# Last expert pair summed by products with weighted marks, and the pool projection taken tile by tile of tokens

## The chip, the cores and the metric

The kernel runs on one core of one Trainium2 chip. The metric is device microseconds for one execution, the median of three runs. The core's engines are TensorE (PE, with PEld for its weight loads), VectorE (DVE), ScalarE (ACT), GpSimd (POOL) and SyncE (SP), which issues most DMAs.

## What is computed

A two-layer transformer on 512 tokens of width 1024. Each layer mixes tokens (latent attention in layer 0, multi-scale pooling in layer 1, cross-attention on a memory of 256 rows in both), projects, adds, and then adds a mixture of 32 experts of which each token takes 2. What the change touches is the end of the experts and what comes next:

```python
x = x + jnp.concatenate([mix, xa], axis=-1) @ w_o[i]
x = x + hierarchical_moe(rmsnorm(x, g_ffn[i]), ...)
# inside hierarchical_moe
for e in range(N_EXPERTS):
    a = jax.nn.silu(t @ w_gate[e]) * (t @ w_up[e])
    y = y + comb[:, e:e + 1] * (a @ w_down[e])
# layer 1 starts with
h = rmsnorm(x, g_mix[1]);  z = h @ w_in_pool[0]      # 1024 x 1024
# and after layer 1
return rmsnorm(x, g_final)
```

## The kernel before

Tokens lie in four tiles of 128 (`NT = 4`), the width in eight slices (`KD = 8`). Every engine has its program written out by hand and runs it in that order; semaphores tie them. All matmuls that must be exact use float32, or two float32r parts (a rounded high part and the rest, "hi" and "lo"): hi x hi, hi x lo and lo x hi, 192 products of 128x512 for the pool projection.

**Experts** (`experts(l)` on each engine). The 32 experts go in 16 pairs, 64 token slots to an expert. Pair i: GpSimd gathers its 128 rows, TensorE turns them, multiplies with gate and up, turns the hidden rows, multiplies with down; ScalarE and VectorE copy the 128x1024 result into `YS` (lines 878 and 1202); GpSimd scatters it by an indirect DMA into `expert_rows` in DRAM (line 578). Each pair reads 6 MB of weights on SP's queue, three pairs ahead.

**Behind the last pair.** GpSimd waits until all 16 scatters have landed and raises `moe_done`. SP then loads the scattered rows (line 423, eight DMAs of 512 KB, two for each token tile), and VectorE adds each tile with its two routing weights (line 1232, two instructions of 128x1024 for each tile). In layer 1 the final norm of a tile follows (lines 975, 979, 984; ScalarE's squares and root at 677 and 680) and SP stores it.

**Between the layers.** SP loads the 4 MB of the pool projection's weights behind the last pair's (line 395). ScalarE rounds them to `weights_hi` slice by slice (line 712), VectorE takes the rest, `w_pool_lo` (line 1019): six slices before it adds rows, two behind the tokens. Once all tiles are normed (line 987), TensorE turns the tokens slice by slice (line 1512), ScalarE and VectorE split them (lines 707 and 1010), and TensorE projects (line 1533). GpSimd builds the pooling bands in this time (lines 537 to 546) and then the low parts of the output weights (line 631); VectorE finishes the bands (lines 1448 to 1455) before it copies the first projected tile (lines 1460, 1461). Banks 2 to 5 take the projection in turn.

Of the kernel before, what the change touches and what calls it, by code (L numbers as in the profile page):

```python
# [29 lines left out]
def program(nc, x, mem, positions, g_mix, w_in_mla, g_q_lat, w_uq, g_kv_lat, w_ukv, w_in_pool, w_pool_mix,  # L30
# [32 lines left out]
    with ExitStack() as ctx:  # L63
# [87 lines left out]
        TOK_HI = over("HT", 0, "tokens_hi", [P, KD, S], F32R)  # L151
        TOK_LO = over("T", 0, "tokens_lo", [P, KD, S], F32R)
        MIX_HI = over("XN", 0, "mixed_hi", [P, KD, S], F32R)
        MIX_LO = [over("WE", 2 * RB, "mixed_lo", [P, KD, S], F32R), TOK_LO]
# [67 lines left out]
        YL = [view(HT, 0, 2, D), view(HT, 2 * D, 2, D), view(T, 0, 2, D), view(T, 2 * D, 2, D)]  # L222
# [19 lines left out]
        FIRST_ROWS = view(T, 4096, D)  # L242
        PM = view(T, 1600, 2 * NT, E)
# [40 lines left out]

        def mix_bank(l, n):
            if l == 0:
                return (4, 7)[n] if n < 2 else 3
            return (0, 1, 6, 7)[n % 4]
# [22 lines left out]
        def _(sp):  # L311
# [7 lines left out]
            sp.dma_start(w_mkv.rearrange("p k n -> p (k n)"), feat(w_mem_kv)).then_inc(sem("w_mkv_in"), 16)  # L319
# [12 lines left out]
            for l in range(2):  # L332
                sp.dma_start(slot_dram[l].rearrange("(p n) a -> p (n a)", p=P), INV).then_inc(sem("slot_cleared"), 16)
# [9 lines left out]
            for l in range(2):  # L343
# [48 lines left out]
                if l == 0:  # L392

                    sp.wait_ge(sem("gu_full"), PAIRS - 2)
                    sp.dma_start(w_pool.rearrange("p k n -> p (k n)"), feat(w_in_pool[0]))\
                        .then_inc(sem("w_pool_in"), 16)

                sp.wait_ge(sem("extra_ready"), l + 1)
# [21 lines left out]
                sp.wait_ge(sem("moe_done"), l + 1)  # L420
                for t in range(NT):
                    for j in range(2):
                        sp.dma_start(YL[t][:, j, :], y_dram[l][j * S + t * P:j * S + (t + 1) * P, :])\  # L423
                            .then_inc(sem(f"rows_in_{t}"), 16)
                if l == 0:

                    sp.wait_ge(sem("gu_full"), PAIRS)
                    load_out(sp, 1)
                    sp.wait_ge(sem("y_full"), PAIRS - 2)
# [9 lines left out]
        def _(pool):  # L439
# [28 lines left out]
            link(pool.memset(kr_tok, 0.0))  # L468

# [33 lines left out]
            pool.tensor_copy(kr_tok[:, :, 0:ROPE], kr).then_inc(sem("kr_ready"), 1)  # L503
            pool.tensor_copy(kr_tok[:, :, NOPE:NOPE + HALF], kr[:, :, HALF:]).then_inc(sem("kr_ready"), 1)
            pool.tensor_copy(kr_tok[:, :, NOPE + HALF:QKD], kr[:, :, 0:HALF]).then_inc(sem("kr_ready"), 1)

            pool.wait_ge(sem("w_qkv_in"), 32)
# [17 lines left out]
            for l in range(2):  # L525
                g = GN[:, 3 + l, :].rearrange("p (k a) -> p k a", a=1)
                pool.tensor_tensor(WR[:, l], WR[:, l], wide(g, P, KD, NR), ALU.mult).then_inc(sem("wr_ready"), 1)
# [20 lines left out]
            for l in range(2):  # L548
# [25 lines left out]
                def scatter(i):  # L574
                    g, b = PAIRS * l + i, i % 2
                    pool.wait_ge(sem("ys_act"), g + 1)
# [8 lines left out]
                for i in range(PAIRS):  # L585
                    if i + 4 < PAIRS:
                        gather(i + 4)
                    scatter(i)
                for b in range(2):
                    pool.wait_ge(sem(f"scattered_{b}"), 16 * (PAIRS // 2) * (l + 1))  # L590
                pool.wait_ge(sem("extra_ready"), l + 1)
                rounds = pool.value_load(extra[0:1, 0:1], min_val=0, max_val=ROUNDS - 1)  # L592
                with pool.If(rounds > 0):  # L593
                    pool.wait_ge(sem("slot_cleared"), 16 * 2)
# [40 lines left out]

        def turn_bank(m, k):

            return (0, 1, 6, 7)[k % 4] if m == 1 else k % 2
# [21 lines left out]
        def rows_of(n):  # L660
            return rows2 if n in (2, 4) else XN

        @block.scalar
        def _(act):
            def norm_squares(n):

                src = norm_source(n)
                for t in range(NORM_TILES[n]):
                    wait_tile(act, n, t)
# [3 lines left out]
                    if t == 0 and n in (2, 4):  # L673
# [4 lines left out]
                        .then_inc(sem("squares"), 1)  # L678
                    act.wait_ge(sem("var"), TILES[n] + t + 1)
# [7 lines left out]
            def norm_turned(n):  # L687

                if n == 3:
# [1355 lines left out]
```

## Time and profile before

| what | value |
|---|---|
| median of three runs | 952.39 us (952.29 to 954.34) |
| the profiled execution's own time | 951.11 us |
| its span | 949.4 us |
| granted TensorE clock, mean over the span | 0.964 |
| busy: PE / DVE / ACT / POOL | 782.4 / 308.7 / 242.9 / 138.7 us |
| DMA | 258.29 MB, mean 272 GB/s |

### The profile page before, as it was taken

To read this page: it belongs to the slowest core of one execution; us is meant where nothing else is said; L and a number is where in the kernel's file an instruction comes from. 1 tells how busy PE (TensorE), PEld (TensorE's weight loads), DVE (VectorE), ACT (ScalarE), POOL (GpSimd) and SP (SyncE) were. 2 spreads that over 40 slices of the span, in tenths; PEclk is the share of its full clock that TensorE was granted. 3 is DMA by queue.
4 is the path that set the end of the run, shared out by engine and by line. 5 is a ranking of instruction groups with operands and counts; after the bars stand their busy time and mean duration, and the time that the engine had idled before them with its cause. 6 is when DMAs were issued, how large, how long until landed. Compare 5 with 4: busy or idle time off the path is not lost. (4 is left out here: it accounts for less than half of the span.)

```text
span 949.4 us, 12000 instructions
## 1 busy us (share of the span) xinstructions
PE 782.4 (82%) x4884; PEld 513.5 (54%) x4884; DVE 308.7 (33%) x599; ACT 242.9 (26%) x534; POOL 138.7 (15%) x166
## 2 busy tenths in 40 slices
PE   4998989899999997777770798899899997777850
PEld 3676445578765554443430687488655553444420
DVE  4146676913521111101017814513521111111106
ACT  4245666602211111101015404502211111111102
POOL 4010010400121111110005400200121110100000
PEclk9999999999999999999995799999999999999995
DMA  9800000075799999999987300185799999999926
GB/s 330 288 1 1 0 1 1 1 287 223 280 361 419 419 419 420 420 419 421 421 362 286 107 1 1 37 369 215 310 342 421 419 421 419 419 420 421 413 110 260
DMA packets 53049, 258.29 MB, mean 272 GB/s; under 512 B 13922, under 2 KB 14978, under 8 KB 27904
## 3 DMA queue, kind: packets, MB, share of 16 engines
q1 hardware_dynamic: 43808, 241.18, 62.5%
q0 software_dynamic: 9184, 16.31, 4.9%
q8 instruction: 41, 0.67, 0.3%
q14 instruction: 16, 0.13, 0.0%
HBM read 250.51 MB, written 23.20 MB: 288 GB/s over the span
## 5 line engine op out<-in xcount | busy, mean ns | idle before, releaser
L1644 PE MATMUL bank<-WE,T 128*64 128x256 f32 x1408 | 158.4, 380 | 25.1 <-DMA WE<-in_w_expert_up_dram 12.5
L1644 PEld LDWEIGHTS bank<-WE,T 128*64 128x64 f32 x1408 | 105.2, 137 | 84.2 <-issue 24.5
L1195 DVE TENSOR_TENSOR T<-bank,T 128x256 f32<-128x256 f32 x32 | 13.6, 424 | 246.3 <-ACT T L864 246.2
L1657 PE MATMUL bank<-WE,T 128*64 128x512 f32 x352 | 80.4, 598 | 15.5 <-ACT T L871 13.7
L578 POOL DMA_INDIRECT expert_rows<-T,SIDX x32 | 32.1, 1003 | 394.3 <-DVE T L1202 394.3
L1644 PE MATMUL bank<-WIN,T 128*64 128x256 f32 x640 | 72.4, 381 | 17.1 <-DMA WIN<-in_w_expert_gate_dram 9.0
L864 ACT ACTIVATE T<-bank 128x256 f32<-128x256 f32 x32 | 12.3, 384 | 249.6 <-PE bank L1644 249.6
L1644 PEld LDWEIGHTS bank<-WIN,T 128*64 128x64 f32 x640 | 47.5, 137 | 45.6 <-issue 16.4
L1202 DVE COPY T<-bank 128x512 f32<-128x512 f32 x32 | 22.1, 691 | 137.7 <-PE bank L1657 137.7
L1657 PEld LDWEIGHTS bank<-WE,T 128*64 128x64 f32 x352 | 25.0, 136 | 55.7 <-issue 38.2
L878 ACT ACTIVATE T<-bank 128x512 f32<-128x512 f32 x32 | 19.1, 597 | 134.0 <-PE bank L1657 134.0
L1573 PE MATMUL bank<-w_out_hi,mixed_hi 128*128 128x512 f32 x128 | 51.0, 399 | 0.9 <-POOL w_out_lo L631 0.9
L1512 PE MATMUL bank<-ident,XN 128*128 128x128 f32 x80 | 17.5, 370 | 41.4 <-DVE XN L987 31.2
L1573 PE MATMUL bank<-w_out_lo,mixed_hi 128*128 128x512 f32 x128 | 49.9, 390 | 0.0
L1657 PE MATMUL bank<-XN,T 128*64 128x512 f32 x160 | 39.9, 643 | 10.4 <-issue 7.5
L1512 PEld LDWEIGHTS bank<-ident,XN 128*128 128x128 f32 x80 | 13.6, 206 | 45.9 <-DVE XN L987 33.8
L1533 PE MATMUL bank<-WIN,HT 128*128 128x416 f32 (+1 forms) x128 | 36.3, 446 | 0.0
L1638 PEld LDWEIGHTS bank<-ident,HT 128*128 128x128 f32 x240 | 29.0, 194 | 10.8 <-issue 10.8
L1638 PE MATMUL bank<-ident,HT 128*128 128x128 f32 x240 | 34.7, 288 | 0.0
L569 POOL DMA_INDIRECT HT<-xn_rows,GIDX x30 | 30.7, 1024 | 26.6 <-DVE GIDX L1141 18.1
L1852 PE MATMUL bank<-T,WE 96*128 96x512 f32 (+3 forms) x96 | 32.0, 454 | 0.0
L631 POOL TENSOR_TENSOR w_out_lo<-WE,w_out_hi 128x1024 fp32r<-128x1024 f32 x8 | 20.7, 2603 | 75.9 <-ACT w_out_hi L721 75.9
(290 smaller groups left out, 1228.8 us busy)
## 6 DMA issues: line engine op xcount, KB each, us to landing
WE<-in_w_expert_gate_dram SPq DMA_DIRECT2D x44, 1024.0 KB, 23.9
WE<-in_w_expert_up_dram SPq DMA_DIRECT2D x44, 1024.0 KB, 22.8
WE<-in_w_expert_down_dram SPq DMA_DIRECT2D x44, 1024.0 KB, 23.1
WIN<-in_w_expert_gate_dram SPq DMA_DIRECT2D x20, 1024.0 KB, 24.4
WIN<-in_w_expert_up_dram SPq DMA_DIRECT2D x20, 1024.0 KB, 23.1
XN<-in_w_expert_down_dram SPq DMA_DIRECT2D x20, 1024.0 KB, 22.8
WE<-in_w_o_dram SPq DMA_DIRECT2D x4, 2048.0 KB, 24.2
xn_rows<-HT SPq DMA_DIRECT2D x8, 512.0 KB, 2.8
```

The costliest lines, as they stand in the source:

```text
L569: pool.indirect_dma_start(out=XG[:, b, :], out_offset=None, in_=xn_dram[l], in_offset=bass.IndirectOffsetOnAxis(ap=GIDX[:, i:i + 1], axis= ...
L578: pool.indirect_dma_start(out=y_dram[l], out_offset=bass.IndirectOffsetOnAxis(ap=SIDX[:, i:i + 1], axis=0), in_=YS[:, b, :], in_offset=Non ...
L631: pool.tensor_tensor(OUT_LO[1][:, j, k, :], w_out[1][:, j, k, :], out_hi(1, j)[:, k, :].bitcast(F32), ALU.subtract).then_inc(sem("w_out_lo ...
L878: act.activation(YS[:, i % 2, 0:D // 2], bank(6), ACT.Copy).then_inc(sem("ys_act"), 1)
L1202: dve.tensor_copy(YS[:, i % 2, D // 2:], bank(7)).then_inc(sem("ys_dve"), 1)
L1512: ins = pe.transpose(bank(turn_bank(int(n == 3), k))[:, t * P:(t + 1) * P], XN[:, t, k:D:KD], ident[:, :])
L1533: ins = pe.matmul(bank(banks_of(t, j))[:, 0:b - a], tokens[:, k, t * P:(t + 1) * P], w[:, k, a:b], start=(k == 0 and m == 0), stop=(k == K ...
L1573: ins = pe.matmul(bank(2 + t), a[:, k, t * P:(t + 1) * P], w, start=(i == 0 and m == 0), stop=(i == KD - 1 and m == 2))
L1638: yield pe.transpose(bank(k // 4)[:, (k % 4) * P:(k % 4 + 1) * P], XG[:, b, k:D:KD], ident[:, :])
L1644: ins = pe.matmul(out_[half(e), :], XGT[:, b, k, half(e)], units[e][:, k * FE:(k + 1) * FE], start=(k == 0), stop=(k == KD - 1))
L1657: ins = pe.matmul(bank(6 + j)[half(e), :], AT[:, k, half(e)], units[e][:, k * D + j * 512:k * D + (j + 1) * 512], start=(k == 0), stop=(k ...
L1852: pe.matmul(bank(b)[:, at:at + width], qT[e][0:QKD, t * P:(t + 1) * P], kT[e][0:QKD, 0:width], start=True, stop=False)
```

## The change

1. **Empty rows.** `expert_rows` of both layers is filled with zeros at the start: GpSimd clears 1024 columns of `T`, and SP sends two DMAs of 4 MB from it. The copies that later write over these columns wait for them.
2. **Last pair.** Its rows are not scattered. In the router VectorE makes marks `LAST` for it (token x slot, weighted, six more instructions); TensorE turns them in pair 0, ScalarE copies them to `HOT`, and TensorE's pair 1 waits for that copy. Behind pair 15 eight float32 products of 128x512 (`HOT` x `YS`) give the sum for each token tile in PSUM, which VectorE adds to `X` in halves.
3. **Scattered rows** of pairs 0 to 14 are loaded as soon as they have landed, into other places (`YL`), behind all the pool weights, which now come as two DMAs. VectorE adds those of token tiles 0 and 1 between its hidden product and its `YS` copy of pair 15, tiles 2 and 3 later.
4. **Pool projection** by token tiles: a tile of `X` (not normed) is turned, split and multiplied; the next tile's turning sits in the middle of a tile's products. The norm's factor is applied when the projected tile is copied out. GpSimd takes the low part of five of the eight weight slices (`LATE`), VectorE of three. ScalarE rounds slices 0 to 3 ahead and 4 to 7 behind token tile 0.
5. GpSimd's band matrices come behind its five slices.

```diff
@@ SP
+            sp.wait_ge(sem("constants"), 4)
+            for l in range(2):
+                z = zeros.rearrange("p (a n) -> p a n", a=1).to_broadcast([P, 2 * NT, D])
+                sp.dma_start(y_dram[l].rearrange("(a p) n -> p a n", p=P), z).then_inc(sem("cleared"), 16)
...
+                for b in range(2):
+                    sp.wait_ge(sem(f"scattered_{b}"), 16 * SCATTERED[b] * (l + 1))
+                for t in range(NT):
+                    for j in range(2):
+                        sp.dma_start(YL[l][t][:, j, :], y_dram[l][j * S + t * P:j * S + (t + 1) * P, :])\
+                            .then_inc(sem(f"rows_in_{t}"), 16)
@@ GpSimd
+                    for k in range(LATE):
+                        pool.wait_ge(sem("w_hi"), KD + k + 1)
+                        pool.tensor_tensor(POOL_LO[:, k, :], w_pool[:, k, :], W_HI[:, k, :].bitcast(F32), ALU.subtract)\
+                            .then_inc(sem("w_out_lo"), 1)
                     pool.wait_ge(sem("moe_done"), 1)
+                    pool.wait_ge(sem("y_full"), PAIRS)
                     band_matrices()
@@ ScalarE, norm_squares
+                    if n == 3 and t == 1:
+                        for k in range(KD // 2, KD):
+                            split(k)
...
+                    if n == 3:
+                        for b in range(2):
+                            act.wait_ge(sem("tok_T"), 2 * KD + 2 * t + b + 1)
+                            for k in range(4 * b, 4 * b + 4):
+                                ins = act.activation(TOK_HI[:, t, k, :], bank(b, 4, P)[:, k % 4, :], ACT.Copy,
+                                                     scale=GN[:, 2, k:k + 1])
+                            ins.then_inc(sem("tok_hi"), 1)
@@ VectorE, experts
                 for i in range(PAIRS):
                     hidden(i)
                     if i + 1 < PAIRS:
                         rows_turned(i + 1)
+                    else:
+                        scattered_rows(0)
+                        scattered_rows(1)
                     rows_out(i)
...
+                last_rows(0)
                 for t in range(NT):
+                    if 2 <= t + 1 < NT:
+                        scattered_rows(t + 1)
+                    if l == 0:
+                        turned(t)
+                    else:
+                        norm_tile(5, t)
+                    if t + 1 < NT:
+                        last_rows(t + 1)
+                    if l == 0:
+                        norm_tile(3, t)
+                        if t == 1:
+                            for k in range(LATE, KD):
+                                split(k, KD + k + 1, w_pool, POOL_LO)
@@ TensorE
+                for t in range(NT):
+                    for j in range(2):
+                        pe.matmul(bank(COMB_AT[t] + j), HOT[:, t * P:(t + 1) * P], YS[:, (PAIRS - 1) % 2, j * 512:(j + 1) * 512],
+                                  start=True, stop=True).then_inc(sem("combined"), 1)
...
+            def pool_project(t):
+                pe.wait_ge(sem("tok_lo"), KD + 2 * t + 2)
+                if t < 2:
+                    pe.wait_ge(sem("x_moe"), t + 2)
+                elif t == 2:
+                    pe.wait_ge(sem("x_moe"), NT)
+                else:
+                    pe.wait_ge(sem("u_act"), 1)
+                    pe.wait_ge(sem("u_dve"), 2)
```

The order on TensorE between the layers, before; `xn` is raised when a token tile is normed:

```order
L1512 MATMUL bank<-ident,XN 128x128 [waits xn] x4
L1512 MATMUL bank<-ident,XN 128x128 x12
L1512 MATMUL bank<-ident,XN 128x128 [waits tok_lo]
L1512 MATMUL bank<-ident,XN 128x128 x3
L1512 MATMUL bank<-ident,XN 128x128 [waits tok_lo]
```

and now, in the same place (L1831 are the products with `HOT`, L2058 turns a token tile, L2077 projects):

```order
L1831 MATMUL bank<-T 128x512 [waits ys_dve,ys_act]
L1831 MATMUL bank<-T 128x512 x7
L2058 MATMUL bank<-ident,X 128x128 [waits x_moe]
L2058 MATMUL bank<-ident,X 128x128 x7
L2077 MATMUL bank<-weights_hi,tokens_hi 128x512 [waits w_hi,x_moe,tok_lo]
L2077 MATMUL bank<-weights_hi,tokens_lo 128x512
```

All eight products with `HOT` stand ahead of the first turning. The order on VectorE at pair 15, before:

```order
L1190 COPY T<-bank 128x512 [waits xt_full]
L1202 COPY T<-bank 128x512 [waits scattered_0,y_full]
L1195 TENSOR_TENSOR T<-bank,T 128x256 [waits sg_ready]
L1202 COPY T<-bank 128x512 [waits scattered_1,y_full]
L1211 TENSOR_LOAD extra [waits extra_ready]
```

and now, from the last pair's hidden product (L1247) on:

```order
L1247 TENSOR_TENSOR T<-bank,T 128x256 [waits sg_ready]
L1259 SCALAR_TENSOR_TENSOR X<-XN,wtok,X 128x1024 [waits rows_in_0]
L1259 SCALAR_TENSOR_TENSOR X<-XN,wtok,X 128x1024 [waits dve_step]
L1259 SCALAR_TENSOR_TENSOR X<-WE,wtok,X 128x1024 [waits rows_in_1,dve_step]
L1259 SCALAR_TENSOR_TENSOR X<-WE,wtok,X 128x1024 [waits dve_step]
L1254 COPY T<-bank 128x512 [waits scattered_1,y_full,dve_step]
```

The copy of the last pair's rows (L1254) now stands behind four sums of scattered rows. The order on VectorE ahead of its first copy of a projected tile, before:

```order
L1010 SCALAR_TENSOR_TENSOR tokens_lo<-bank,GN,tokens_hi 128x512 [waits tok_hi] x8
L1019 TENSOR_TENSOR w_pool_lo<-WE,weights_hi 128x1024 [waits w_hi] x2
L1448 RECIPROCAL T<-T 128x64 [waits band_sums]
L1450 SCALAR_TENSOR_TENSOR T<-T 128x16 [waits dve_step]
L1450 SCALAR_TENSOR_TENSOR T<-T 128x16 x3
L1455 SCALAR_TENSOR_TENSOR T<-ident,T 128x128 [waits bands_ready]
```

and now, from the low part of the last token tile (L1050) on, the copies (L1549, L1550) being behind the eight instructions at L1542:

```order
L1050 SCALAR_TENSOR_TENSOR tokens_lo<-bank,GN,tokens_hi 128x128 [waits tok_hi]
L1050 SCALAR_TENSOR_TENSOR tokens_lo<-bank,GN,tokens_hi 128x128 x3
L1014 TENSOR_SCALAR stat<-stat 128x1 [waits squares]
L1018 RECIPROCAL stat<-stat 128x1 [waits root]
L1535 RECIPROCAL T<-T 128x64 [waits band_sums]
L1537 SCALAR_TENSOR_TENSOR T<-T 128x16 [waits dve_step]
L1537 SCALAR_TENSOR_TENSOR T<-T 128x16 x3
```

The bands now wait for the last token tile, where they waited for the first projection's operands.

## Rows read from the trace of the kernel before

**Rows 1.** Chain that ended last: start us, us, what.

```profile
924.37 4.49 DMA HT<-expert_rows
928.88 1.29 DVE X L1232
...
945.05 1.28 DVE XN L984
```

**Rows 2.** TensorE in time: start, us, instructions; in brackets idle before and releaser.

```profile
493.23 3.65 PE L1657 MATMUL bank<-WE,T 128*64 128x512 f32 x16 [0.47 <-ACT T L871]
...
526.76 5.89 PE L1512 MATMUL bank<-ident,XN 128*128 128x128 f32 x29 [0.99 <-DVE XN L987]
532.41 0.48 PE L1533 MATMUL bank<-weights_hi,tokens_hi 128*128 128x512 f32 x1
...
577.63 0.39 PE L1533 MATMUL bank<-weights_hi,tokens_lo 128*128 128x512 f32 x1
```

**Rows 3.** Stretches: PE, PEld, DVE, ACT, POOL busy, then clock, DMA share, GB/s.

```profile
500.00:502.00 2.00, 0.00 (x0) 0.00 (x0) 0.00 (x0) 0.00 (x0) 0.00 (x0) 0.80 0.25 94
530.00:532.00 2.00, 2.00 (x12) 2.00 (x11) 1.79 (x3) 1.67 (x3) 0.00 (x0) 0.52 0.01 3
920.00:922.00 2.00, 0.00 (x0) 0.00 (x0) 0.00 (x0) 0.00 (x0) 0.91 (x1) 0.76 0.23 86
```

**Rows 4.** VectorE and ScalarE between the layers.

```profile
534.31 4.55 DVE L1019 TENSOR_TENSOR w_pool_lo<-WE,weights_hi 128x1024 fp32r<-128x1024 f32 x2
539.36 4.25 DVE L1450 SCALAR_TENSOR_TENSOR T<-T 128x16 f32<-128x16 f32 x4
543.64 3.33 DVE L1455 SCALAR_TENSOR_TENSOR T<-ident,T 128x128 f32<-128x128 f32 x8
502.85 7.68 ACT L712 ACTIVATE weights_hi<-WE 128x1024 fp32r<-128x1024 f32 x8 [5.32 <-DMA WE<-in_w_in_pool_dram]
531.54 1.98 ACT L707 ACTIVATE tokens_hi<-bank,GN 128x512 fp32r<-128x512 f32 x3 [0.17 <-PE bank L1512]
```

**Rows 5.** GpSimd, low parts of output weights: together with VectorE, then alone.

```profile
534.56 11.31 POOL L631 TENSOR_TENSOR w_out_lo<-WE,w_out_hi 128x1024 fp32r<-128x1024 f32 x4 [15.62 <-ACT w_out_hi L721]
581.24 2.35 POOL L631 TENSOR_TENSOR w_out_lo<-WE,w_out_hi 128x1024 fp32r<-128x1024 f32 x1 [35.38 <-ACT w_out_hi L721]
```

**Rows 6.** DMA issues, 482 to 485 and 903 to 906: count, us to landing.

```profile
expert_rows<-T,SIDX POOLq DMA_INDIRECT x1, 14.3
...
expert_rows<-T,SIDX POOLq DMA_INDIRECT x1, 7.8
```

**Rows 7.** GpSimd's issues of pair 14's scatter in both layers.

```profile
483.06 0.98 POOL L578 DMA_INDIRECT expert_rows<-T,SIDX  x1 [14.71 <-DVE T L1202]
904.66 0.98 POOL L578 DMA_INDIRECT expert_rows<-T,SIDX  x1 [14.68 <-DVE T L1202]
```

**Rows 8.** Groups of TensorE in layer 0's router: float32 products, then eight turnings.

```profile
L1601 PE MATMUL bank<-HT,T 128*128 128x512 f32 x16 | 7.1, 599 | 0.2 <-DVE T L1122 0.2
L1618 PE MATMUL bank<-ident,T 128*128 128x128 f32 x8 | 1.2, 288 | 0.4 <-DVE T L1134 0.4
```

**Rows 9.** The end of layer 1: ScalarE's first square, VectorE around it.

```profile
918.48 0.69 DVE L1202 COPY T<-bank 128x512 f32<-128x512 f32 x1 [4.74 <-PE bank L1657]
935.77 2.60 DVE L1232 SCALAR_TENSOR_TENSOR X<-T,wtok,X 128x1024 f32<-128x1024 f32 x2
...
940.11 2.60 DVE L1232 SCALAR_TENSOR_TENSOR X<-T,wtok,X 128x1024 f32<-128x1024 f32 x2
931.51 1.06 ACT L677 ACTIVATE XN<-X 128x1024 f32<-128x1024 f32 x1 [12.44 <-DVE X L1232]
```

**Rows 10.** Start: SP's last early issue, first copy over the zeros' source, stores of rows.

```profile
43.15 0.91 SPq L333 DMA_DIRECT2D slot_table<-SIDX  x2
81.68 0.60 ACT L736 ACTIVATE T<-bank 128x512 f32<-128x512 f32 x1 [2.67 <-PE bank L1799]
xn_rows<-HT SPq DMA_DIRECT2D x8, 512.0 KB, 2.8
```

More of the change, by code:

```diff
@@ L468, in _ @@
             link(pool.memset(kr_tok, 0.0))
+            link(pool.memset(zeros, 0.0))
             pool.memset(stat[:, 48:49], 0.0).then_inc(sem("constants"), 1)
@@ L701, in norm_turned @@
                         .then_inc(sem("hT_act"), 1)
-            def turned(m, gain_of=None):
-                for k in range(KD):
-                    act.wait_ge(sem("tok_T"), KD * 2 + k + 1)
-                    g = 1.0 if gain_of is None else GN[:, gain_of, k:k + 1]
-                    act.activation(TOK_HI[:, k, :], bank(turn_bank(m, k)), ACT.Copy, scale=g).then_inc(sem("tok_hi"), 1)
             def split(k):
-                act.wait_ge(sem("w_pool_in"), 16)
+                act.wait_ge(sem("w_pool_in" if k < KD // 2 else "w_pool_late_in"), 16)
                 act.activation(W_HI[:, k, :], w_pool[:, k, :], ACT.Copy).then_inc(sem("w_hi"), 1)
@@ L1240, in experts, with late_step @@
-                norm_tile(2 * l + 3, NT - 1)
+                    after = [2]
+                    def late_step(ins):
+                        after[0] += 1
+                        ins.then_inc(sem(f"x_dve_{l}"), 1)
+                        dve.wait_ge(sem(f"x_dve_{l}"), dve.snap(3 * PAIRS * rounds + after[0]))
+                    late = small[:, 0:2 * NT]
+                    late_step(dve.tensor_scalar(small[:, 8:8 + 2 * NT], slot_pos[:, :], float(S * PAIRS), -float(S * PAIRS),
+                                                ALU.is_ge, ALU.mult))
@@ new lines, in experts @@
+                    late_step(dve.tensor_tensor(late, slot_pos[:, :], small[:, 8:8 + 2 * NT], ALU.add))
+                    late_step(dve.scalar_tensor_tensor(out=late, in0=late, scalar=float(SLOTS * PAIRS),
+                                                       in1=wtok[:, :, :].rearrange("p j t -> p (j t)"), op0=ALU.is_ge,
+                                                       op1=ALU.mult))
+                    dve.wait_ge(sem(f"x_weights_{l}"), dve.snap(16 * 6 * PAIRS * rounds + 16 * (PAIR + 2 * NT)))
@@ new lines, in experts, with last_rows @@
+                    for t in range(NT):
+                        for j in range(2):
+                            late_step(dve.scalar_tensor_tensor(out=X[:, t, :], in0=YX[t][:, j, :],
+                                                               scalar=late[:, j * NT + t:j * NT + t + 1], in1=X[:, t, :],
+                                                               op0=ALU.mult, op1=ALU.add))
+                    dve.sem_inc(sem("settled"), 1)
+                def last_rows(t):
+                    for j in range(2):
+                        dve.wait_ge(sem("combined"), 2 * NT * l + 2 * t + j + 1)
+                        part = X[:, t, j * 512:(j + 1) * 512]
+                        ins = dve.tensor_tensor(part, bank(COMB_AT[t] + j), part, ALU.add)
+                    ins.then_inc(sem("x_moe"), 1)
@@ L1442, in _ @@
             experts(0)
-            turned(1, 2)
-            for k in range(KD - 2, KD):
-                split(k, KD + k + 1, w_pool, POOL_LO)
             dve.wait_ge(sem("band_sums"), 1)
@@ L1963, in _ @@
+            turn_tokens(0)
+            for t in range(NT):
+                pool_project(t)
             pe.wait_ge(sem("u_act"), NT)
```

240 lines of the change are left out of this document (145 added, 95 removed).

## The prediction

> **What bounds the kernel now.** The page comes first: TensorE is busy for most of the span, and in the experts the weights' DMA is. The change leaves the experts' 16 pairs alone but for a few instructions, so I read the two places behind the last pair. The chain that ended last says what the end waits for: scatter, load of the scattered rows (4.49 us), then VectorE alone from 928.88 to 946.33 [rows 1]. TensorE in time shows the other place: the last pair's products end at 496.88 and the projection starts at 532.41, 35.5 us in which it only turns tokens, and ends at 578.0 [rows 2]. There the length is set by VectorE's and ScalarE's programs, in their written order, and by when the pool weights and the scattered rows land. TensorE's granted clock falls in these gaps to 0.50, the 1.2 GHz level: 4.3 us after its last work once (the 0.80 of the stretch 500 to 502), 2.6 us after it at the end of layer 1 (0.76 of 920 to 922). It came back some 5.1 us into the dense turning that starts at 526.76 [rows 2, 3].
>
> **Between the layers, step by step (times of the trace).** *Rows.* ScalarE's first rounding starts at 502.85, released by the pool weights' DMA [rows 4]. The scattered rows stand behind these weights on SP's queue. Pair 14's scatter was issued at 483.06 and took 14.3 us, so they can be asked for from 497.4 [rows 6, 7]. By the queue, token tile 0's 1 MB follows in 2.5 us (6 MB of a pair take about 15, the step from one scatter to the next [rows 7]), at 505.4, tile 1's at 507.9. If the queue is no bar it is 497.4 + 4.9 = 502.3 (the 4.49 us load and its issue [rows 1]).
>
> *Four sums ahead of the last copy.* 2.6 us a tile [rows 9], 5.2 in all. GpSimd now takes low parts of 2.35 us at this time; beside VectorE four took 11.31 instead of 9.4, and VectorE's two took 4.55 where one is some 1.2 (a sum of that size 1.29) [rows 1, 4, 5]. They took turns. GpSimd starts its first slice at about 499 (first half of the weights, one rounding of 0.96), so the third ends at 506.1 and a fourth comes between: 0.75 + 2.35 = 3.1 us. The Trainium skill ("SBUF — State Buffer", "Who interferes with whom") says that a VectorE instruction with two SBUF inputs and a GpSimd one that reads SBUF exclude each other for the whole instruction. The trace agrees (2.35 + 1.2 + 1.0 = 4.55), and by free sharing the sum would be 3.1 us less; that speaks against this change. With the copy (0.7) `YS` is ready at 505.4 + 5.2 + 3.1 + 0.7 = 514.4, although pair 15's products end at 496.9. Bounds: 508 and 515.
>
> *Products.* Eight float32 products took 7.13 us at full clock [rows 8]. After 17 us of idleness the clock is low: 5.1 us of them at half speed, so 9.7 us, to 524.1; all eight stand ahead of the first turning. Turning a tile is 1.16 us at full clock [rows 8].
>
> *First token tile.* ScalarE's high part is now eight 128x128 copies with a scale. None is in the trace. 128x512 with a scale takes 0.65 each [rows 4]; a quarter of that (0.16) is below, 0.65 above. I take 0.3, between the two but nearer the small end, as most of a copy is its length: 2.6 us from the fourth turning (524.7), 527.3. VectorE's last four low parts 0.9, the two adds of token tile 1 (the bank must be free) 1.3: the projection starts at 529.5, 2.9 us sooner than before.
>
> *Its end.* ScalarE rounds slices 4 to 7 only behind token tile 0's root: 0.4 + 3.9 = 533.8, then the square 1.25, eight high parts 2.6, 537.7. VectorE: low parts 0.9, adds 1.3, factor 0.6, then its three weight slices at 1.22, 544.2. TensorE needs the last of them and nine products more (0.227 each): tile 0 done at 546.3. Before, at 578.0 - 3 x 10.9 = 545.4. **+0.9.**
>
> *Turnings.* Before, all stood ahead of the projection. Two of the later three now lie in tiles 1 and 2: **+2.3.**
>
> *Token tile 3* must have the first projected tile copied out of banks 6 and 7. TensorE gets there at 546.3 + 24.1 = 570.4. VectorE's copies stand behind the bands, and the bands behind token tile 3's low part. That tile is turned by 563; high part 565, low 566, factor 566.6; bands. They took 8.1 us from 538.8 to 546.9 beside GpSimd's low parts [rows 4, 5], which ScalarE now releases at the same moment; alone I make it 3 (bound). Then 0.8 for the copies: 570.4 to 575.5, a stall of 0 to 5.1, I take **+3.0.** Sum between the layers **+6.2.**
>
> **At the end of layer 1.** Pair 14's scatter: 904.66 + 7.8 = 912.5 [rows 6, 7]; first rows at 917.4, second at 919.9; sums to 922.6 and the copy to 923.3, where it now starts at 918.48 [rows 9]. The clock has fallen 2.6 us behind TensorE's end by then. Two products at half speed 3.6, an add behind them 0.7: 927.7. Token tile 0's square, table load, root and factor took 4.3 (931.51 to 935.8), now with nothing beside them: 932.1. Then three adds of a tile at 1.3, two tiles with sums and norm at 4.34 (935.77 to 940.11), and the last square and norm uncovered, 3.1: 947.7 against 946.33 [rows 1, 9]. **+1.4.** What is saved, the scatter and its wait (10.4 us from 918.48 to 928.88), is spent on the late copy (4.8), products (4.4), ScalarE's uncovered squares and table load, and adds.
>
> **Costed at nothing.** The six instructions of marks (about 2.3 us) lie in VectorE's idle time of layer 0's router, 4 us ahead of the row table; four turnings and a copy in pair 0 delay TensorE by about 1.2 us where the weights of later pairs are queued 20 us deep, and the DMA sets the pace. If that cover is gone it is 2.4 us. The zeros: 8 MB from 44.1, needed at 81.68 [rows 10]. At the pace of the weights (6 MB in 15 us) they end at 64. At one 512 KB store in 2.8 us after another they end at 89, and cost 7. I take 0.
>
> The sum is +7.6 us on an execution of 951.11, 1.3 under the median of 952.39; on the median 960.0, and I round down to 959.5.
>
> **Rivals.** *A. As summed*, 959.5, its own range 955 to 962: 0.40. *B. The clock falls again*, in TensorE's waits in token tile 0 (524 to 529, and some 5 us for VectorE's slices), and its first 5 us after each run at half speed: +1.4 on the path through ScalarE and +2.5 on the products behind. For it: falls after 2.6 and 4.3 us [rows 3]; against it: products stand between. 963.5: 0.18. *C. Zeros late*, 966: 0.05. *D. Scattered rows early* (the faster one): the rows aren't held by the weights or by GpSimd, so that `YS` is ready at 508 (-6.2) and at 919.2 at the end, where the clock is still high (-4.1 and -1.8). It gives 947.5 and decides when 9.5 of these 12 us come. For it: from 500 to 502 the DMA is busy for a quarter only [rows 3]; against it: ScalarE really waited until 502.85, and the rows use the same sixteen. 0.24. *E. Nothing to be measured*: copies of 0.16 and no stall at token tile 3, so -5.3, 954: 0.13. I don't see how the change could fail to do what it says.
>
> **Numbers.** The range leaves out C's top and half of D's low end: 948 to 966. 0.2% (1.9 us) is about what a measurement of this kernel can tell from no change. Slower: A, B, C, 0.63; same 0.13; faster 0.24.
>
> **What would show it.** In the profile after: VectorE's last copy of layer 0 at 513 to 515, not at 497; the eight products taking 9 to 10 us at clock 0.5 at first; projection from 529 with a hole before 544; a second hole before token tile 3, released by VectorE's copy; the projection's end 5 to 7 us later; the last copy of layer 1 some 5 us behind ScalarE's. I am wrong if the rows land much sooner than the weights let me think, if 128-wide copies are much cheaper, or if GpSimd and VectorE pass each other freely.

## The result: slower by 1.9%, not by 0.8%

The changed kernel takes 970.45 us (median of four runs, 967.53 to 972.49), the kernel before, in runs beside it, 953.16. The ratio is 1.019, with a 95% interval of 1.0171 to 1.0209. The forecast was 959.5 us with a range of 948 to 966: slower was right, the size was not, and the time lies outside the range.

The profiled execution took 972.49 us (span 970.8), 21.4 us of span more than before's 949.4. I cut both traces at the same four places. In the changed kernel these rows are (ScalarE's last copy of layer 0, SP's load of `g_ffn` behind the pool layer's projection, ScalarE's last copy of layer 1, VectorE's last operation; start, us, instruction):

```profile
500.29 0.60 ACT L913 ACTIVATE T<-bank 128x512 f32<-128x512 f32 x1 [3.77 <-PE bank L1738]
613.69 0.35 SPq L370 DMA_DIRECT2D T<-in_g_ffn_dram  x1
937.28 0.60 ACT L913 ACTIVATE T<-bank 128x512 f32<-128x512 f32 x1 [3.78 <-PE bank L1738]
966.43 1.28 DVE L1027 SCALAR_TENSOR_TENSOR XN<-X,stat,MKV 128x1024 f32<-128x1024 f32 x1
```

Before they stand at 496.93, 594.95, 918.48 and 945.05 (the last two in [rows 1, 9], the first two here):

```profile
496.93 0.60 ACT L878 ACTIVATE T<-bank 128x512 f32<-128x512 f32 x1 [3.75 <-PE bank L1657]
594.95 0.35 SPq L352 DMA_DIRECT2D T<-in_g_ffn_dram  x1
```

| stretch | before | after | difference |
|---|---|---|---|
| up to the last copy of layer 0 | 496.9 | 500.3 | +3.4 |
| **between the layers** | 98.0 | 113.4 | **+15.4** |
| layer 1 up to its last copy | 323.5 | 323.6 | +0.1 |
| from there to the last result | 27.9 | 30.4 | +2.6 |

**Up to the last copy.** Of the 3.4 us, 2.3 are there at layer 0's router, and 1.5 of these come in one place: TensorE's clock stood at 0.50 for longer around 190 us, in a product that the change doesn't touch. The same two microseconds of before, then of the changed kernel (columns as in [rows 3]):

```profile
192.00:194.00 2.00, 1.97 (x13) 1.09 (x15) 0.00 (x0) 0.00 (x0) 0.00 (x0) 1.00 0.00 0
```

```profile
192.00:194.00 2.00, 1.42 (x5) 0.58 (x6) 0.00 (x0) 0.67 (x2) 0.00 (x0) 0.50 0.00 0
```

The eleven experiments on the changed kernel below share this part word for word. In eight of them the last copy starts at 496.1 to 498.1, in three at 499.6 to 500.4, and these three are late in the same place: the output projection behind that product starts at 195.9 to 196.6 there and in the changed kernel, at 194.1 to 194.8 in the eight. So the 3.4 us belong for the most part to that one execution, and what the change costs up to here lies between nothing and 1 us: the median of the eight is 497.2, and three of them start sooner than the kernel before. A stretch is therefore a better measure of an edit than a median of four runs that lie 5 us apart, though a stretch too varies by 1.7 us where one such low clock falls into it (below).

**Between the layers, in order.** VectorE (start, us, instructions, idle before and what ended it):

```profile
508.96 5.01 DVE L1259 SCALAR_TENSOR_TENSOR X<-XN,wtok,X 128x1024 f32<-128x1024 f32 x2 [13.42 <-DMA XN<-expert_rows]
514.00 2.61 DVE L1259 SCALAR_TENSOR_TENSOR X<-WE,wtok,X 128x1024 f32<-128x1024 f32 x2
516.64 0.69 DVE L1254 COPY T<-bank 128x512 f32<-128x512 f32 x1
...
543.86 3.48 DVE L1059 TENSOR_TENSOR w_pool_lo<-WE,weights_hi 128x1024 fp32r<-128x1024 f32 x3
...
571.63 0.43 DVE L1537 SCALAR_TENSOR_TENSOR T<-T 128x16 f32<-128x16 f32 x4
572.10 9.83 DVE L1542 SCALAR_TENSOR_TENSOR T<-ident,T 128x128 f32<-128x128 f32 x8
581.85 0.47 DVE L1549 TENSOR_SCALAR XN<-bank,stat 128x256 f32<-128x256 f32 x1
```

The copy comes 16.4 us behind ScalarE's, and the bands (L1542) hold the copies of the first projected tile for ten. GpSimd, beside the two, first the pool weights' low parts, then the output weights':

```profile
502.65 10.23 POOL L659 TENSOR_TENSOR w_pool_lo<-WE,weights_hi 128x1024 fp32r<-128x1024 f32 x4 [15.32 <-ACT weights_hi L746]
...
571.98 9.63 POOL L667 TENSOR_TENSOR w_out_lo<-WE,w_out_hi 128x1024 fp32r<-128x1024 f32 x4 [28.04 <-ACT w_out_hi L755]
```

TensorE, where [rows 2] showed turnings and one dense projection:

```profile
517.48 10.15 PE L1831 MATMUL bank<-T 128*128 128x512 f32 x16 [17.23 <-DVE T L1254]
527.46 1.05 PE L2058 MATMUL bank<-ident,X 128*128 128x128 f32 x8
532.82 0.47 PE L2077 MATMUL bank<-weights_hi,tokens_hi 128*128 128x512 f32 x1 [4.30 <-issue]
...
545.12 0.50 PE L2085 MATMUL bank<-w_pool_lo,tokens_hi 128*128 128x512 f32 x1 [1.12 <-DVE w_pool_lo L1059]
546.25 0.50 PE L2085 MATMUL bank<-w_pool_lo,tokens_hi 128*128 128x512 f32 x1 [0.63 <-DVE w_pool_lo L1059]
547.39 3.91 PE L2085 MATMUL bank<-w_pool_lo,tokens_hi 128*128 128x512 f32 x9 [0.63 <-DVE w_pool_lo L1059]
...
582.86 0.77 PE L2077 MATMUL bank<-weights_hi,tokens_hi 128*128 128x512 f32 x1 [7.91 <-DVE XN L1550]
...
592.85 3.79 PE L2085 MATMUL bank<-w_pool_lo,tokens_hi 128*128 128x512 f32 x16
```

The projection ends at 596.6 (before 578.0). It has three holes: 4.30 us before it starts, three waits in token tile 0 for VectorE's low parts, and 7.91 us before token tile 3. Behind each the clock is low (last columns: clock, DMA share, GB/s):

```profile
534.00:536.00 2.00, 2.00 (x6) 1.52 (x6) 1.97 (x2) 2.00 (x3) 1.96 (x1) 0.50 0.33 117
548.00:550.00 2.00, 2.00 (x6) 1.56 (x5) 1.82 (x2) 0.00 (x0) 0.00 (x0) 0.50 0.00 0
584.00:586.00 2.00, 2.00 (x7) 1.54 (x6) 0.28 (x1) 0.00 (x0) 0.00 (x0) 0.50 0.00 0
```

**The end of layer 1.** VectorE from the sums of token tile 1 to the first norm, then ScalarE:

```profile
940.08 2.60 DVE L1259 SCALAR_TENSOR_TENSOR X<-WIN,wtok,X 128x1024 f32<-128x1024 f32 x2 [1.43 <-DMA WIN<-expert_rows]
942.72 0.69 DVE L1254 COPY T<-bank 128x512 f32<-128x512 f32 x1
945.64 0.69 DVE L1312 TENSOR_TENSOR X<-bank,X 128x512 f32<-128x512 f32 x1 [2.23 <-PE bank L1831]
...
949.09 0.15 DVE L1014 TENSOR_SCALAR stat<-stat 128x1 f32<-128x1 f32 x1 [1.21 <-ACT XN L712]
950.61 0.17 DVE L1018 RECIPROCAL stat<-stat 128x1 f32<-128x1 f32 x1 [1.36 <-ACT stat L725]
```

```profile
949.08 1.28 ACT L725 ACT_TABLE_LOAD   x1
```

The copy stands 5.4 us behind ScalarE's, the first add waits 2.23 us for its product, and VectorE waits 1.21 and 1.36 us for a square and for a table. Before, VectorE had two more sums of scattered rows to do beside them [rows 1, 9]. From there on a token tile takes 5.65 us (952.01 to 957.66) where it took 4.34 [rows 9]: 1.3 us for the two adds from the banks.

### The profile page after: what moved, and what is told of

Its sections match the earlier page's. It is cut to its first block, busy times and chain, and to the rows that moved or that the text cites. A ratio compares the mean times of both kernels' runs of the same rounds, so it can differ in the third digit from the quotient of the medians.

```text
span 970.8 us, 12183 instructions
## 1 busy us (share of the span) xinstructions
PE 805.3 (83%) x4924; PEld 523.7 (54%) x4924; DVE 321.9 (33%) x640; ACT 247.6 (26%) x560; POOL 141.4 (15%) x170
## 4 chain that ended last, share of the span: by engine, by line
PE 53%; DMA 23%; SPq 9%; DVE 9%; ACT 3%; issue 2%; POOL 0%; ACTq 0%; POOLq 0%; DVEq 0%
PE bank L1725 10%; DMA WE<-in_w_expert_up_dram 10%; PE bank L1654 9%; DMA WIN<-in_w_expert_up_dram 9%; SPq L358 8%; PE bank L1738 5%; PE bank L1614 4%; PE bank L2077 3%; PE bank L1950 2%; DMA expert_rows<-T,SIDX 2%; DVE X L1259 2%; PE bank L1682 1%; PE bank L1637 1%; PE bank L1971 1%; PE bank L1831 1%
## 5 line engine op out<-in xcount | busy, mean ns | idle before, releaser
L1247 DVE TENSOR_TENSOR T<-bank,T 128x256 f32<-128x256 f32 x32 | 13.6, 425 | 248.0 <-ACT T L899 247.9
L608 POOL DMA_INDIRECT expert_rows<-T,SIDX x30 | 30.1, 1003 | 366.8 <-DVE T L1254 366.8
L1725 PEld LDWEIGHTS bank<-WIN,T 128*64 128x64 f32 x640 | 47.5, 137 | 45.9 <-issue 16.4
L1254 DVE COPY T<-bank 128x512 f32<-128x512 f32 x32 | 22.1, 692 | 127.6 <-PE bank L1738 127.6
L1654 PE MATMUL bank<-w_out_hi,mixed_lo 128*128 128x512 f32 x128 | 50.0, 391 | 0.0
L1831 PE MATMUL bank<-T 128*128 128x512 f32 x32 | 18.9, 756 | 23.5 <-DVE T L1254 23.5
L2077 PE MATMUL bank<-weights_hi,tokens_hi 128*128 128x512 f32 x64 | 28.1, 438 | 12.2 <-DVE XN L1550 7.9
L712 ACT ACTIVATE HT<-X 128x1024 f32<-128x1024 f32 x12 | 12.6, 1054 | 92.3 <-DVE X L1078 75.8
L1719 PEld LDWEIGHTS bank<-ident,HT 128*128 128x128 f32 x240 | 29.1, 194 | 10.8 <-issue 10.8
## 6 DMA issues: line engine op xcount, KB each, us to landing
expert_rows<-T SPq DMA_DIRECT2D x2, 4096.0 KB, 17.7
```

What stands on the lines that cost most here:

```text
L608: pool.indirect_dma_start(out=y_dram[l], out_offset=bass.IndirectOffsetOnAxis(ap=SIDX[:, i:i + 1], axis=0), in_=YS[:, b, :], in_offset=Non ...
L1254: dve.tensor_copy(YS[:, i % 2, D // 2:], bank(7)).then_inc(sem("ys_dve"), 1)
L1654: ins = pe.matmul(bank(2 + t), a[:, k, t * P:(t + 1) * P], w, start=(i == 0 and m == 0), stop=(i == KD - 1 and m == 2))
L1719: yield pe.transpose(bank(k // 4)[:, (k % 4) * P:(k % 4 + 1) * P], XG[:, b, k:D:KD], ident[:, :])
L1725: ins = pe.matmul(out_[half(e), :], XGT[:, b, k, half(e)], units[e][:, k * FE:(k + 1) * FE], start=(k == 0), stop=(k == KD - 1))
L1831: pe.matmul(bank(COMB_AT[t] + j), HOT[:, t * P:(t + 1) * P], YS[:, (PAIRS - 1) % 2, j * 512:(j + 1) * 512], start=True, stop=True).then_in ...
```

## Experiments

All are edits of the changed kernel but the last. The stretches are cut as above, from the profiled execution of each; the time is the median, the ratio that to the kernel before.

### The copies ahead of the bands

```
+            projected(0)
             dve.wait_ge(sem("band_sums"), 1)
...
-            for t in range(NT):
...
+            for t in range(1, NT):
+                projected(t)
```

`projected(t)` holds the two copies, into `U` and `QC`, of token tile t; behind the wait come the bands.

> The changed kernel with VectorE's two copies of token tile 0 (U and QC, lines 1549 and 1550) ahead of the band work in its order; all else is the same. In the changed kernel's trace the eight band operations stand for 9.83 us ahead of these copies, TensorE waits 7.91 us for them before token tile 3 and then runs for some 5 us at the low clock. Theory (the order on VectorE makes the wait): the wait shrinks to under 1 us, the low clock behind it goes too, and the time falls by 8 to 10.5 us to some 961. Rival (the bands are only late because GpSimd is at work, and what is late next is the bands themselves for the windows' products): the gain is under 4 us, and a wait for the bands shows in front of the windows' products.

959.17 us, ratio 1.0063 (1.0046 to 1.008); between the layers 105.2 us, 8.2 less. VectorE, behind the two copies (568.22 and 568.62):

```profile
569.01 0.54 DVE L1544 RECIPROCAL T<-T 128x64 f32<-128x64 f32 x1
569.59 4.45 DVE L1546 SCALAR_TENSOR_TENSOR T<-T 128x16 f32<-128x16 f32 x4
574.08 5.53 DVE L1551 SCALAR_TENSOR_TENSOR T<-ident,T 128x128 f32<-128x128 f32 x8
```

The bands are still slow, and cost nothing: TensorE passes into token tile 3 without a stall. The theory holds for the wait and for the low clock behind it: where the projection ends, 9.9 us are gained. The stretch shows less, as sixteen products behind the projection met a low clock in this trace; in the changed kernel, before the change and in the experiment with both orders they took 2.00 us. This trace, then that of both orders:

```profile
586.73 3.66 PE L1892 MATMUL bank<-MKV,WE 64*128 64x256 f32 x16 [0.88 <-DVE WE L1556]
```

```profile
577.15 2.00 PE L1891 MATMUL bank<-MKV,WE 64*128 64x256 f32 x16 [0.87 <-DVE WE L1555]
```

The medians differ by 11.3 us, somewhat more than the 8 to 10.5 that I had expected; the low clock around 190 us, which only the changed kernel's trace of the two shows, can be part of that.

### GpSimd's output weights later

```
                     band_matrices()
+                    pool.wait_ge(sem("zp_full"), 2 * NT)
                     for n in range(KD):
```

> The changed kernel with GpSimd's eight subtractions for w_out of layer 1 (line 667) held until the last projected token tile; the order on VectorE stays. Theory (VectorE and GpSimd exclude each other while both read SBUF): the eight band operations fall from 9.83 us to about the 3.33 us they took before the change, TensorE's wait of 7.91 us falls to about 1.4 us, and the time falls by 6 to 9 us. Rival (GpSimd beside it costs nothing; the bands are long by themselves in their new place): the bands stay near 9.8 us and the time stays at 970.

962.03 us, ratio 1.0097 (1.0078 to 1.0116); between the layers 105.3 us. The order on VectorE is unchanged, and the bands are:

```profile
569.34 0.43 DVE L1538 SCALAR_TENSOR_TENSOR T<-T 128x16 f32<-128x16 f32 x4
569.80 1.25 DVE L1543 SCALAR_TENSOR_TENSOR T<-ident,T 128x128 f32<-128x128 f32 x8
```

Eight operations take 1.25 us without GpSimd beside them and 9.83 with it, and TensorE passes into token tile 3 with 0.47 us of idleness. The 7.91 us were therefore made by two things at once, an order and an exclusion, and taking away either ends them. I had expected 3.33 us for the bands, but that row of before lay beside GpSimd too [rows 4, 5]. The sixteen products behind the projection took 3.68 us here as well. The Trainium skill ("SBUF — State Buffer", "Who interferes with whom") has VectorE with two SBUF inputs and GpSimd reading SBUF block each other for whole instructions. The trace agrees: operations of 0.16 us (1.25 for eight) wait behind ones of 2.35 us [rows 5].

### The last copy first

```
-                    else:
-                        scattered_rows(0)
-                        scattered_rows(1)
                     rows_out(i)
...
+                scattered_rows(0)
+                scattered_rows(1)
                 last_rows(0)
```

> The changed kernel with VectorE's copy of the last pair's product (line 1254) ahead of the four sums of scattered rows of token tiles 0 and 1, in both layers. Theory (the products with the marks start late because their copy stands behind sums that wait for a transfer): in layer 0 the copy starts at about 500.5 instead of 516.6, the eight products end before the sums do, and turning token tile 0 starts at about 518.5 instead of 528.5; with some low clock in the wait the gain between the layers is 6 to 10 us; at the end of layer 1 the copy starts 5 us sooner and the last row 1 to 4 us sooner. Together the time falls by 7 to 13 us. Rival (the sums and the scatter of pair 14 decide when token tile 0 is complete, and the projection waits for splits or for the other tiles anyway): under 4 us.

958.9 us, ratio 1.0068 (1.005 to 1.0087); between the layers 104.9 us (8.5 less), the end 27.6 (2.8 less, and what it was before). VectorE, then TensorE:

```profile
498.06 0.69 DVE L1254 COPY T<-bank 128x512 f32<-128x512 f32 x1 [4.75 <-PE bank L1737]
506.78 4.97 DVE L1259 SCALAR_TENSOR_TENSOR X<-XN,wtok,X 128x1024 f32<-128x1024 f32 x2 [8.03 <-DMA XN<-expert_rows]
```

```profile
498.90 7.10 PE L1830 MATMUL bank<-T 128*128 128x512 f32 x16 [0.88 <-DVE T L1254]
515.77 1.97 PE L2057 MATMUL bank<-ident,X 128*128 128x128 f32 x8 [9.77 <-DVE X L1309]
521.64 0.76 PE L2076 MATMUL bank<-weights_hi,tokens_hi 128*128 128x512 f32 x1 [3.90 <-issue]
```

The products now run in the wait for the scattered rows, at full clock (7.10 us). The turning starts at 515.8 instead of 527.5, but at low clock, 1.97 us instead of 1.05: the price of having waited.

### GpSimd's pool weights later

```
+                    pool.wait_ge(sem("ys_dve"), PAIRS)
                     for k in range(LATE):
```

> The changed kernel with GpSimd's five low parts of the pool weights (line 659) held until VectorE's last copy of layer 0. Theory (the four sums are long because GpSimd excludes VectorE): the two sums of token tile 0 fall from 5.01 to about 2.6 us, the last copy comes 2.4 us sooner and the time falls by 1 to 3 us, unless the slices, now at 515 to 528, put off turned token tile 0's low parts. Rival (the sums wait for their transfer, not for GpSimd): the sums stay near 5 us and the time stays within 1 us of 970.

967.37 us, ratio 1.0156 (1.0139 to 1.0173); between the layers 110.5 us, 2.9 less. Token tile 0's sums:

```profile
506.51 2.60 DVE L1260 SCALAR_TENSOR_TENSOR X<-XN,wtok,X 128x1024 f32<-128x1024 f32 x2 [13.23 <-DMA XN<-expert_rows]
```

2.60 us instead of 5.01, so the exclusion costs 2.4 us there, and the transfer sets only the start. The last copy comes 2.6 us sooner, about as expected.

### Both orders, and on from there

Each of the next five adds one edit to the one ahead of it. First, both reorderings of VectorE.

> The changed kernel with both orders on VectorE turned round: the last copy ahead of the four sums (both layers), and the copies of token tile 0 ahead of the bands. Alone the first took 8.5 us from the stretch between the layers and 2.8 us from the end, the second 8.2 us from the stretch between the layers. Theory (two waits that lie one behind the other, each paid for in full): the gains add up, the stretch between the layers falls from 113.4 to about 96.7 us, and the time is 953 +- 2 us, that of the kernel before. Rival (each hides part of the other, as a tile that comes sooner waits longer for GpSimd): the stretch stays over 100 us and the time over 956.

949.16 us, ratio 0.998 (0.9965 to 0.9995); between the layers 95.1, the end 27.6. The gains add up (18.3 us where the two made 16.7). The other 1.6 are no gain of the edits: they are the sixteen products behind the projection, 2.00 us here and 3.66 in the trace with the copies ahead. The median lies under the 951 to 955 that I had given, in twelve runs that spread from 946.8 to 953.56. With these two orders the change no longer makes the kernel slower.

```
+                    pool.wait_ge(sem("x_moe"), 1)
                     for k in range(LATE):
```

> As both orders turned round, and GpSimd's five low parts of the pool weights wait until token tile 0 is complete, so that they lie beside no sum of scattered rows. Theory (GpSimd's work doubles the two sums it meets, 4.97 us against 2.60): the stretch falls by another 2 to 3 us, to about 951. Rival (the low parts, now at about 512 to 524, come late or slow VectorE elsewhere): no gain, 952 to 956.

948.05 us, ratio 0.9951 (0.9934 to 0.9967); between the layers 93.1, 2.0 less. The first two sums take 2.60 us instead of 4.99. The two intervals touch, so the medians alone don't tell this gain.

```
-                    if n == 3 and t == 1:            # ScalarE: slices 4 to 7
+                    if n == 3 and t == 0:
...
-                        if t == 1:                   # VectorE: their low parts
+                        if t == 0:
```

> As the one with the low parts behind the sums, and ScalarE rounds weight slices 4 to 7 ahead of its square of token tile 0, VectorE makes their three low parts behind token tile 0 and not behind tile 1. Theory (TensorE waits 1.13 + 0.63 + 0.63 us for these low parts in token tile 0, and its clock falls to 0.50 behind that wait, some 2 us more): the time falls by 3 to 5 us against the same without it, to 946 to 949. Rival (VectorE's parts now lie ahead of the sums of tile 2 and put these off): within 1.5 us of it.

943.08 us, ratio 0.9911 (0.9896 to 0.9926); between the layers 88.9, 4.1 less. The holes in token tile 0 are gone, and the low clock behind them: the longest hole left inside the projection is one of 1.37 us, ahead of token tile 1, and from 526 to 538 the clock is at 1.00. What is late next shows at once: the three low parts now lie beside GpSimd's, take 8.59 us instead of 3.48, and hold up the rows of tile 2 and with them token tile 1:

```profile
518.27 8.59 DVE L1060 TENSOR_TENSOR w_pool_lo<-WE,weights_hi 128x1024 fp32r<-128x1024 f32 x3
```

```profile
532.96 0.47 PE L2081 MATMUL bank<-weights_hi,tokens_hi 128*128 128x512 f32 x1 [1.37 <-DVE X L1310]
```

```
-                for t in range(NT):
...
+                for t in range(NT if l else 2):
+                    combine(t)
...
+            for n in range(6):
+                combine(2, count=False)      # repeats that nobody reads
             turn_tokens(0)
+            combine(2)
+            combine(3)
```

> As the one with the sooner splits, and in layer 0 TensorE does the products of token tiles 2 and 3 behind the turning of tile 0, and fills the wait ahead of that turning with six repeats of tile 2's pair of products, whose result nobody reads, to stay busy. Theory (the wait for the sums lets the granted clock fall to 0.50 for the turning and the first twelve products of the projection, about 3.3 us): the clock stays at 1.0 there and the time falls by 2.5 to 3.5 us, to 943 to 946. Rival (the repeats last longer than the wait, or the clock comes back no sooner): the turning starts later and the time stays or rises.

944.3 us, ratio 0.991 (0.9895 to 0.9924); between the layers 90.3. No gain. TensorE:

```profile
500.69 13.97 PE L1838 MATMUL bank<-T 128*128 128x512 f32 x32 [0.88 <-DVE T L1255]
515.12 1.16 PE L2067 MATMUL bank<-ident,X 128*128 128x128 f32 x8 [0.46 <-DVE X L1310]
...
536.03 0.49 PE L2086 MATMUL bank<-weights_hi,tokens_hi 128*128 128x512 f32 x1 [3.05 <-DVE X L1310]
```

The repeats do keep the clock up (turning 1.16 us instead of 1.97), and the time so won is spent in front of token tile 1: 3.05 us for VectorE, and a low clock behind it (0.58 in the stretch 536 to 538). My theory missed that VectorE's 8.71 us of low parts were the next bound. The next experiment takes that away.

```
-        LATE = 5
+        LATE = 4
...
-                    for k in range(LATE):     # GpSimd
+                    for k in range(LATE, KD):
...
+                if l == 0:                    # VectorE, behind its last copy
+                    for k in range(LATE):
+                        split(k, KD + k + 1, w_pool, POOL_LO)
...
```

> As the one with busy waits (944.3), with the low parts of the pool weights shared out another way: VectorE makes those of slices 0 to 3 right behind its last copy, where it waits 8 us for the scattered rows, and GpSimd those of slices 4 to 7 behind the sums. Theory (VectorE's three low parts took 8.59 and 8.71 us beside GpSimd's, held up tile 2's rows, made TensorE wait 1.37 and 3.05 us ahead of token tile 1, and its clock fell in that wait): that wait goes, the clock stays at 1.0 through the projection, and the stretch between the layers falls from 90.3 (and 88.9 without the busy waits) to 85 to 87 us, the time to 940 +- 1.5. Rival (TensorE waits for something else in the same place, such as GpSimd's slices): 943 to 945.

937.79 us, ratio 0.9849 (0.9824 to 0.9874), a little under the 938.5 to 941.5 that I had given; between the layers 85.5, as expected. This stretch of its trace, like all from 500 to 552, has the clock at 1.00:

```profile
528.00:532.00 4.00, 4.00 (x19) 3.34 (x18) 1.64 (x2) 0.01 (x1) 2.65 (x7) 1.00 0.53 140
```

### The end of layer 1

To the kernel with the sooner splits:

```
             experts(1)
+            act.activation(SG[:, 0:1], ident[:, 0:1], ACT.Sqrt)
             norm_squares(5)
...
+                    if t + 1 < NT:
+                        last_rows(t + 1)
                     if l == 1:
                         norm_tile(5, t)
```

> As the one with the sooner splits (943.1), and at the end of layer 1 ScalarE takes one square root of a constant ahead of its squares, so that its table is loaded in the wait, and VectorE adds the products of the next token tile ahead of the norm of this one. Theory (VectorE waits 1.21 us for the square of token tile 0 and 1.36 us for the table, with nothing else to do): the end falls from 27.6 to about 25 us, the time by 2 to 3 us to 940.5 +- 1. Rival (the adds wait for TensorE's products, or each norm now comes 1.3 us later): within 1 us of 943.

939.62 us, ratio 0.9862 (0.9838 to 0.9886); the end is 24.05 us instead of 27.6, and between the layers, where the two programs are the same, 88.7 against 88.9. The table loads right behind the last copy, and the adds of tile 1 fill the wait for the square. What each of the two edits is worth alone wasn't tried.

The last one joins both lines:

```
+                    pe.matmul(bank(COMB_AT[t] + j), ident[:, :], X[:, t, j * 512:(j + 1) * 512], start=True, stop=False)
...
+                act.activation(YL[1][t][:, 0, :], YL[1][t][:, 0, :], ACT.Copy, scale=wtok[:, 0, t:t + 1])
```

> As the shared low parts and the new order at the end together, and in layer 1 TensorE adds the residual rows to the products (a product with the identity into the same bank), ScalarE scales the first scattered row and VectorE adds the second to it and then the bank: two of VectorE's full-width operations for each token tile instead of three. Theory (the end of layer 1 is VectorE's chain, 5.65 us for each token tile): the step falls to 4.4 us, the end to some 21 us, the time to 933 to 937. Rival (TensorE's eight more products, at fp32, come too late for the tiles, or ScalarE's scaling does): the end stays at 24 us or more, the time at 938 or more.

936.51 us, ratio 0.982 (0.9793 to 0.9846), the shortest of all, though not clear of the 937.79 of the shared low parts, as the intervals overlap; and its end is 24.07 us, no shorter than with the new order alone. VectorE's step did fall, to 4.3 us (926.85 to 931.18). ScalarE's scaling waits for the rows of tile 3, and the table load stands behind it, so that the first norm comes late:

```profile
918.15 1.15 ACT L1002 ACTIVATE WIN<-WIN,wtok 128x1024 f32<-128x1024 f32 x1 [1.53 <-DMA WIN<-expert_rows]
919.32 1.28 ACT L1004 ACT_TABLE_LOAD   x1
```

```profile
921.89 0.15 DVE L1020 TENSOR_SCALAR stat<-stat 128x1 f32<-128x1 f32 x1 [2.46 <-ACT XN L713]
```

That is the rival's mechanism, and the end fits it (24 us or more); the time, though, lies in the 933 to 937 us of the theory, whose end of 21 us didn't come. It is there by the rest of the kernel and not for the theory's reason. Between the layers this execution took 87.1 us with the program that took 85.5 above: the sixteen products met the low clock again (3.68 us). The table load ahead of the scaling wasn't tried.

### The zeros alone

```
+            link(pool.memset(zeros, 0.0))
...
+                sp.dma_start(y_dram[l].rearrange("(a p) n -> p a n", p=P), z).then_inc(sem("slot_cleared"), 16)
```

> The kernel before with the zero fill alone: one more memset on GpSimd and the two transfers of 4096 KB that write zeros over the expert rows of both layers, and the waits for them; the products with marks and the projection by token tiles are not there. Theory (the fill lies in a stretch where no transfer is waited for; what it costs is the memset of 0.73 us ahead of the other constants): 952 to 953.5, within 0.2% of the kernel before. Rival (the start is where the changed kernel loses the 3.4 us by which its last pair ends later in its profiled run): 954.5 to 956.

952.24 us, ratio 0.9995 (0.9982 to 1.0008); its last copy of layer 0 starts at 496.51. The fill costs nothing that can be measured, and the rival, that it makes the last pair end 3.4 us later, is out. In the changed kernel its two transfers land in 17.7 us:

```profile
expert_rows<-T SPq DMA_DIRECT2D x2, 4096.0 KB, 17.7
```

## Why the prediction was wrong, step by step

Times of the trace after are given less the 3.4 us by which its last copy of layer 0 is late.

- **`YS` ready at 514.4**: 513.9. Four sums, one of the pairs held up by GpSimd by 2.4 us (I had 3.1). Right.
- **Products 9.7 us, projection from 529.5**: 10.15 us, 529.4. Right. Eight high parts took 2.17 us (I had 2.6).
- **Token tile 0 done at 546.3 (+0.9)**: 547.9. VectorE's low parts were on time (the last at 543.9, where I had 544.2), but the clock fell behind the wait for them: nine products took 3.91 us where I had 0.227 each. This is rival B's mechanism; tile 0 is done 1.6 us later than forecast, where B had 3.9.
- **Turnings inside the projection +2.3**: tiles 1 and 2 with their turnings took 23.7 us (551.30 to 574.95), 24.1 expected. Right.
- **The stall before token tile 3, "+3.0", bounds 0 to 5.1**: 7.91. This is the step that failed. I took for the bands' upper bound what they took before, 8.1 us, and then a value between that and a 3 us "alone". But what they took before was only the rest of GpSimd's run, which had 7.1 us to go when they began (538.8 to 545.87) [rows 5]; now they meet the whole of it. So both ends were off: alone they take 2.2 us (0.53, 0.43, 1.25), and with GpSimd released at the same moment, which I had written down myself, 10.8 (571.06 to 581.85). A value between two ends was the wrong choice, since the condition that decides between them was known to be met.
- **Behind the stall**, token tile 3 took 13.8 us (582.86 to 596.64) instead of 10.9, as it ran at clock 0.50 until about 588. **The sum had no term for this +2.9**, and rival B looked only at token tile 0.
- **End of layer 1 +1.4**: +2.6. The wait for tile 1's rows is 1.43 us that I had at nought, and the adds of token tile 0 ended at 947.9, 10.6 us behind ScalarE's last copy, where I had 9.2.
- **Costed at nothing**: the zeros, right, by an experiment of their own. Marks, turnings and copy put pair 0 off by 0.4 to 0.5 us in the trace after (the shift against before goes from 2.3 to 2.7). Up to the last copy the runs show between nothing and 1 us, and can't tell more.

Between the layers the forecast was +6.2 and the trace says +15.4: 4.9 more for the stall, 2.9 for the clock behind it, 1.6 for the clock in token tile 0, 0.4 less for tiles 1 and 2, and 0.2 behind the projection. Rival D, the scattered rows early, was wrong in its condition: they were no sooner than the sum had them. Yet what it was after can be had another way: the last copy need not wait for them at all, and moving it won 8.5 and 2.8 us. That the time moved the way I had said is owed to the steps that were right; its size was missed, and not by chance.

The change can be worth having: the same products with marks and the same projection by token tiles, with some of VectorE's, ScalarE's and GpSimd's work in another order, take 943.08 us, 0.9% less than the kernel before, and 937.79 with TensorE kept busy and the low parts shared out. How much the kernel before would gain by steps of that kind wasn't tried.

## What to carry to other kernels

When an edit moves small operations of VectorE beside a run of GpSimd's large ones, cost them by GpSimd's time and not by their own, and ask first what stands behind them in the program. Where a transfer is waited for, put in front of the wait everything that doesn't need it, a copy that frees another engine above all. A hole on TensorE's path costs its own length and can cost a low clock behind it (1.6 and 2.9 us here), so each hole in a sum wants that second term, or a reason for leaving it out: single holes of 1.37 us (the sooner splits) and 1.58 us (at 539.01 in the kernel before) had the clock at 1.00 behind them.

## What was not expected of the hardware

- Eight 128x128 operations of VectorE with two SBUF inputs took 1.25 us alone, 9.83 us beside four GpSimd operations of 9.63 us in all, and 5.53 us where GpSimd ended on their way. That is about two small ones for each large one, but in the trace with the shared low parts it was one: four 128x16 operations, 0.43 us alone, took 9.06 beside four of GpSimd's. What held in each trace where the two met is the end: VectorE's last small operation ended 0.3 to 1.3 us behind GpSimd's run (581.93 and 581.61 in the changed kernel). Operations whose first input is a bank kept their time beside GpSimd: the eight of `L1050` took 2.16 us in the changed kernel, and as much beside GpSimd's 10.33 us of low parts in the trace with the shared low parts.
- The clock fell behind short waits too: ahead of the 0.50 of the stretch 548 to 550 TensorE had waited 1.12, 0.63 and 0.63 us with products between. With those waits gone and the long one filled with products that nobody reads, it stayed at 1.00. A single wait of 1.37 us left it at 1.00 too.
